# Norms summed as columns of tokens, the inverse spread by a product, the affine part shared by VectorE and ScalarE

## The chip, the cores and the metric

One core of a Trainium2 chip runs the whole program. The metric is the device time of one execution in microseconds (us), as the median of three runs. The engines named here are TensorE (PE in the profile, with its weight loads as PEld), VectorE (DVE), ScalarE (ACT), GpSimd (POOL) and SyncE (SP).

## The reference, cut to what matters

Two layers of a diffusion backbone run over 640 tokens (512 latent, 128 context) of width 1024. Six root-mean-square norms are part of it: one ahead of each mixer and each expert stage (four, with an affine part that differs between the two token groups), one over the 2048 inner features of the SSD mixer, and the final one.

```python
def rmsnorm(x, g):
    xf = x.astype(jnp.float32)
    xf = xf * lax.rsqrt(jnp.mean(xf * xf, axis=-1, keepdims=True) + EPS)
    return (xf * g.astype(jnp.float32)).astype(x.dtype)

def adaln(x, g, shift, scale):
    return rmsnorm(x, g) * (1 + scale) + shift
...
        hp = adaln(xp, norm_mix_g[i], mod_p[0], mod_p[1])
...
    y = rmsnorm(y.reshape(b, n, SSD_INNER) * jax.nn.silu(z.astype(f32)), norm_g)
...
    y_prompt = rmsnorm(xp, final_norm_g)
```

## The kernel before

Activations lie with features on the partitions: `k.x` is 128 partitions x 8 feature tiles (`KT`) x 640 tokens (`T`), in fp32. Tokens form five blocks of 128 (`NC`), and two segments (`SEG`): 512 latent and 128 context tokens. `k.ps` is PSUM in four slots of 1024 fp32.

The program is a chain of phases. Each phase is a block in which every engine has its own short program, tied by semaphores; at its end the semaphores are cleared and all engines meet at a barrier (`Core.stage`). So no work of the next phase, and no load of it, starts ahead of the end of a norm.

`norm_phase` runs six times. ScalarE squares one feature tile after the other into two buffers (line 325). TensorE multiplies a 128x128 matrix of ones with each squared tile (`both`, lines 176 and 177: a piece of 512 tokens and one of 128), accumulating over the tiles, so that every partition holds the sum of every token. ScalarE takes the root of the 128x640 result (line 328) and VectorE its reciprocal (line 340). Then `finish` applies it.

For the four norms of `adaln_phase`, VectorE does all of `finish`: a small gain (line 377), eight products with the inverse root (line 380), sixteen multiply-adds by segment in place (line 384), and `split` (lines 364 and 366), which rounds the result to a high part and subtracts for a low part. `parts` says into which tiles: one pair of 640 tokens ahead of the mixers, two pairs (384 and 256 tokens) ahead of the expert stages. The SSD norm (line 950, 16 feature tiles) and the final norm (line 399) apply gain and inverse root in one VectorE instruction per tile. Each fp32 matmul shows in the trace as two matmul records and two weight loads.

Of the kernel before, what the change touches and what calls it, by code (L numbers as in the profile page):

```python
# [16 lines left out]
ALU = mybir.AluOpType  # L17
ACT = mybir.ActivationFunctionType
AX = mybir.AxisListType
F32 = mybir.dt.float32  # L20
# [4 lines left out]
P = 128  # L25
D = 1024
KT = D // P
CTX, LAT = 128, 512
T = CTX + LAT
NC = T // P  # L30
SEG = ((0, LAT), (LAT, T))
CTXC = NC - 1
DEPTH = 2
EPS = 1e-6
# [139 lines left out]
def both(nc, out, lhsT, rhs, start, stop):  # L174

    nc.tensor.matmul(out[:, 0:LAT], lhsT, rhs[:, 0:LAT], start=start, stop=stop)  # L176
    return nc.tensor.matmul(out[:, LAT:T], lhsT, rhs[:, LAT:T], start=start, stop=stop)  # L177
# [129 lines left out]
def norm_phase(k, name, src, tiles, finish, out_dram=None):  # L307


    nc = k.nc  # L310
    with ExitStack() as ctx:
        sb, sem = k.stage(ctx, name)
        sq, rms, rstd = sb("squares", [P, 2, T]), sb("rms", [P, T]), sb("rstd", [P, T])
        epsc = sb("eps", [P, 1])
        squared, summed, rooted, normed, stored = (sem(s) for s in ("squared", "summed", "rooted", "normed", "stored"))
        eps_set = sem("eps_set")
        block = ctx.enter_context(nc.Block())
        out = k.ps[:, 0, 0:T]

        @block.scalar  # L320
        def _(act):
            for t in range(tiles):
                if t >= 2:
                    act.wait_ge(summed, t - 1)
                nc.scalar.activation(sq[:, t % 2], src[:, t], ACT.Square).then_inc(squared, 1)  # L325
            act.wait_ge(summed, tiles)
            act.wait_ge(eps_set, 1)
            nc.scalar.activation(rms[:], out, ACT.Sqrt, scale=1.0 / (tiles * P), bias=epsc[:]).then_inc(rooted, 1)  # L328

        @block.tensor  # L330
        def _(pe):
            for t in range(tiles):
                pe.wait_ge(squared, t + 1)
                both(nc, out, k.c("ones"), sq[:, t % 2], t == 0, t == tiles - 1).then_inc(summed, 1)

        @block.vector
        def _(dve):
            nc.vector.memset(epsc[:], EPS).then_inc(eps_set, 1)
            dve.wait_ge(rooted, 1)
            nc.vector.reciprocal(rstd[:], rms[:])  # L340
            dve.drain()  # L341
            finish(dve, rstd)
            dve.drain()  # L343
            dve.sem_inc(normed, 1)

        @block.sync
        def _(sp):
            sp.wait_ge(normed, 1)
            if out_dram is not None:
                sp.dma_start(out_dram, k.h[:]).then_inc(stored, 16)  # L350
                sp.wait_ge(stored, 16)
# [10 lines left out]
def split(nc, engine, hi, lo, src):  # L362

    nc.vector.tensor_copy(hi, src)
    engine.drain()
    nc.vector.tensor_tensor(lo, src, hi.bitcast(F32), ALU.subtract)


def adaln_phase(k, layer, half, parts=None):


    nc = k.nc
    with ExitStack() as ctx:
        gain = ctx.enter_context(nc.sbuf_tensor(f"adaln_gain{layer}{half}", [P, KT, 2], F32))

        def finish(dve, rstd):
            nc.vector.scalar_tensor_tensor(gain[:], k.mod[:, layer, 3 * half + 1], 1.0, k.gains[:, 2 * half + layer],
                                           ALU.add, ALU.mult)
            for t in range(KT):
                nc.vector.tensor_tensor(k.h[:, t], k.x[:, t], rstd[:], ALU.mult)  # L380
            dve.drain()
            for t in range(KT):
                for g, (a, b) in enumerate(SEG):
                    nc.vector.tensor_scalar(k.h[:, t, a:b], k.h[:, t, a:b], gain[:, t, g:g + 1],
                                            k.mod[:, layer, 3 * half, t, g:g + 1], ALU.mult, ALU.add)
            if parts is not None:
                dve.drain()
                for hi, lo, a, b in parts:
                    split(nc, dve, hi[:], lo[:], k.h[:, :, a:b])

        norm_phase(k, f"adaln{layer}{half}", k.x, KT, finish)


def final_phase(k):
    nc = k.nc

    def finish(dve, rstd):
        for t in range(KT):
            nc.vector.scalar_tensor_tensor(k.h[:, t], k.x[:, t], k.gains[:, 2 * DEPTH, t, 0:1], rstd[:],  # L399
                                           ALU.mult, ALU.mult)  # L400

    norm_phase(k, "final", k.x, KT, finish, out_dram=k.dram["y"])
# [140 lines left out]
def mixer_input(k, ctx, layer):  # L543

    return [ctx.enter_context(k.nc.sbuf_tensor(f"mixer_in{layer}_{n}", [P, KT, T], F32R)) for n in ("hi", "lo")]
# [379 lines left out]
def ssd_mixer(k):  # L925
    nc = k.nc
    with ExitStack() as ctx:
        y = ctx.enter_context(nc.sbuf_tensor("ssd_y", [P, SINNER // P, T], F32))
        with ExitStack() as inner:
            stats = inner.enter_context(nc.sbuf_tensor("ssd_stats_all", [P, 5, NC, 2 * SH], F32))  # L930
            parts = mixer_input(k, inner, 0)
            with ExitStack() as whole:
                k.hidden(whole, "ssd_in")
                adaln_phase(k, 0, 0, [(*parts, 0, T)])
                ssd_steps_phase(k, stats)
            ssd_groups_phase(k, parts, stats, y)
        gain = ctx.enter_context(nc.sbuf_tensor("ssd_gain", [P, SINNER // P], F32))
        with ExitStack() as inner:
            _, sem = k.stage(inner, "ssd_gain")
            got = sem("loaded")  # L940
            block = inner.enter_context(nc.Block())

            @block.sync
            def _(sp):
                sp.dma_start(gain[:], k.dram["ssd_norm"]).then_inc(got, 16)
                sp.wait_ge(got, 16)

        def finish(dve, rstd):
            for t in range(SINNER // P):
                nc.vector.scalar_tensor_tensor(y[:, t], y[:, t], gain[:, t:t + 1], rstd[:], ALU.mult, ALU.mult)  # L950

        norm_phase(k, "ssd_norm", y, SINNER // P, finish)
        out_projection_phase(k, "ssd_out", k.dram["ssd_w_out"], y, SINNER // P, 0)
# [1297 lines left out]
```

## Time and profile before

| what | value |
|---|---|
| median of 3 runs | 6015.25 us (6010.32 to 6016.29) |
| the profiled execution | 6037.57 us, its span 6035.8 us |
| TensorE matmul busy | 4678.0 us (78%), 28258 records |
| VectorE busy | 4238.1 us (70%) |
| ScalarE busy | 1687.7 us (28%) |
| mean granted TensorE clock | 0.887 |

Most of the span is the two dense expert stages. The norms are short stretches between them, in which one engine works at a time; the share of busy time over the span says little of them, so they are read by their own stretches of the timeline. The clock is given as a share of 2.4 GHz: 1.00 is the upper level, 0.50 is 1.2 GHz.

### The profile page before, as it was taken

What the parts mean: (1) busy time and instruction counts of PE and PEld (TensorE: products, weight loads), DVE (VectorE), ACT (ScalarE), POOL (GpSimd) and SP (SyncE); (2) the same over time, 40 slices, a digit from 0 to 9 for tenths busy, and PEclk for the clock granted to TensorE, in tenths of its full rate; (3) what the DMA queues carried; (4) which work ended last, traced back from release to release, by engine and by line L of the source; (5) the groups of instructions that cost most, each with busy time, mean ns of one, the idle gap of its engine ahead of it and who ended that gap; (6) DMA issues with size and microseconds to landing.
All of it is one profiled execution on the core that took longest, in us unless ns stands there. A gap on an engine that the chain in (4) does not pass through costs nothing. (4 is left out here: it accounts for less than half of the span.)

```text
span 6035.8 us, 80931 instructions
## 1 busy us (share of the span) xinstructions
PE 4678.0 (78%) x28258; PEld 4253.8 (70%) x28258; DVE 4238.1 (70%) x8062; ACT 1687.7 (28%) x2272; POOL 853.7 (14%) x548
## 2 busy tenths in 40 slices
PE   4667776766369999998677778777766469999998
PEld 3557676666358988997667667666766359899896
DVE  0455555359869999998555555655449869999998
ACT  0122222212443333333221112222112343333333
POOL 0000000001013333332000000000001013333332
PEclk8688888887689999999799889888987679999999
DMA  8101100101179999996000000000101179999996
GB/s 370 38 11 39 39 29 18 56 24 39 84 298 380 401 392 391 407 399 252 31 25 25 22 13 22 25 20 25 58 24 39 77 289 389 400 401 400 398 407 259
DMA packets 287044, 1058.96 MB, mean 175 GB/s; under 512 B 24176, under 2 KB 130928, under 8 KB 214256
## 3 DMA queue, kind: packets, MB, share of 16 engines
q0 software_dynamic: 73728, 536.90, 22.1%
q1 hardware_dynamic: 176240, 385.02, 17.4%
q10 hardware_dynamic: 36864, 134.23, 5.7%
q8 instruction: 130, 2.13, 0.1%
q14 instruction: 82, 0.67, 0.0%
HBM read 998.92 MB, written 57.15 MB: 175 GB/s over the span
## 5 line engine op out<-in xcount | busy, mean ns | idle before, releaser
L1923 POOL DMA_INDIRECT dense_ring<-in_peer_uv,rows x512 | 768.2, 1500 | 1842.5 <-DVE dense_total L2053 1246.2
L1937 PE MATMUL psum<-peer_in_hi,dense_u_hi 128*128 128x384 f32 x2048 | 691.4, 338 | 71.8 <-DVE dense_u_lo L2035 71.7
L1937 PE MATMUL psum<-peer_in_hi,dense_u_lo 128*128 128x384 f32 x2048 | 690.3, 337 | 0.0
L1937 PE MATMUL psum<-peer_in_lo,dense_u_hi 128*128 128x384 f32 x2048 | 688.9, 336 | 0.0
L2053 DVE SCALAR_TENSOR_TENSOR dense_total<-dense_ring,dense_scaled,dense_total 128x1024 f32<-128x1024 f32 x508 | 628.9, 1279 | 0.1
L2040 DVE SCALAR_TENSOR_TENSOR dense_ring<-dense_ring,tokens 128x1024 f32<-128x1024 f32 x512 | 623.3, 1217 | 0.0
L1948 PE MATMUL psum<-dense_v_hi,dense_a_hi 128*128 128x512 f32 x1536 | 599.7, 390 | 19.3 <-DVE dense_a_lo L2069 19.1
L1948 PE MATMUL psum<-dense_v_hi,dense_a_lo 128*128 128x512 f32 x1536 | 603.0, 393 | 0.0
L1948 PE MATMUL psum<-dense_v_lo,dense_a_hi 128*128 128x512 f32 x1536 | 602.6, 392 | 0.0
L1627 POOL TENSOR_TENSOR top_w_lo<-top_w,top_w_hi 128x1024 fp32r<-128x1024 f32 x32 | 85.3, 2684 | 3271.5 <-ACTq L1594 3271.5
L1937 PEld LDWEIGHTS psum<-peer_in_hi,dense_u_hi 128*128 128x128 f32 x2048 | 387.1, 189 | 85.8 <-DVE dense_u_lo L2035 76.3
L2035 DVE TENSOR_TENSOR dense_u_lo<-dense_u,dense_u_hi 128x1024 fp32r<-128x1024 f32 x256 | 313.6, 1225 | 182.0 <-ACT dense_u_hi L1989 177.3
L1989 ACT CAST dense_u_hi<-dense_u 128x1024 fp32r<-128x1024 f32 x256 | 269.7, 1054 | 464.1 <-DVE dense_v_lo L2067 248.9
L1937 PEld LDWEIGHTS psum<-peer_in_lo,dense_u_hi 128*128 128x128 f32 x2048 | 386.8, 189 | 9.5
L1937 PEld LDWEIGHTS psum<-peer_in_hi,dense_u_lo 128*128 128x128 f32 x2048 | 386.5, 189 | 0.0
L1948 PEld LDWEIGHTS psum<-dense_v_hi,dense_a_hi 128*128 128x128 f32 x1536 | 288.8, 188 | 79.5 <-DVE dense_v_lo L2067 24.5
L1948 PEld LDWEIGHTS psum<-dense_v_hi,dense_a_lo 128*128 128x128 f32 x1536 | 288.6, 188 | 61.0
L1948 PEld LDWEIGHTS psum<-dense_v_lo,dense_a_hi 128*128 128x128 f32 x1536 | 288.6, 188 | 55.3
L2067 DVE TENSOR_TENSOR dense_v_lo<-dense_v,dense_v_hi 128x1024 fp32r<-128x1024 f32 x256 | 311.7, 1218 | 2.6 <-ACT dense_v_hi L2004 2.3
L2008 ACT CAST dense_a_hi<-dense_gelu 128x384 fp32r<-128x384 f32 x256 | 131.6, 514 | 584.7 <-DVE dense_gelu L2065 584.6
L191 PE MATMUL psum<-mixer_in_hi,gdn_w_hi 128*128 128x320 f32 x768 | 182.0, 319 | 118.1 <-DVE gdn_w_lo L359 118.1
L2004 ACT CAST dense_v_hi<-dense_v 128x1024 fp32r<-128x1024 f32 x256 | 266.8, 1042 | 8.5 <-DMA dense_v<-in_peer_uv 8.1
(358 smaller groups left out, 9754.3 us busy)
## 6 DMA issues: line engine op xcount, KB each, us to landing
dense_u<-in_peer_u SPq DMA_DIRECT2D x256, 512.0 KB, 9.3
dense_v<-in_peer_uv ACTq DMA_DIRECT2D x256, 512.0 KB, 9.0
mod_w<-in_w_mod SPq DMA_DIRECT2D x24, 2048.0 KB, 16.4
gate_matrix<-gate_stage SPq DMA_DIRECT2D x12, 4096.0 KB, 11.2
dense_g<-gate_matrix SPq DMA_DIRECT2D x128, 384.0 KB, 12.7
gdn_w<-in_gdn_w_in SPq DMA_DIRECT2D x48, 512.0 KB, 3.3
ssd_w<-in_ssd_w_in SPq DMA_DIRECT2D x40, 512.0 KB, 3.3
top_w<-in_peer_w_q SPq DMA_DIRECT2D x32, 512.0 KB, 3.7
```

The costliest lines, as they stand in the source:

```text
L191: last = nc.tensor.matmul(out[:, b], lhsT, rhs[:, b * BANKED:(b + 1) * BANKED], start=start and n == 0, stop=stop and n == 2)
L1627: nc.gpsimd.tensor_tensor(wlo[:, s].rearrange("p k n -> p (k n)"), w[:, s].rearrange("p k n -> p (k n)"), whi[:, s].rearrange("p k n -> p ...
L1923: nc.gpsimd.indirect_dma_start(out=ring[:, s % RING], out_offset=None, in_=uv_dram, in_offset=bass.IndirectOffsetOnAxis(ap=rows[:, s // NG ...
L1937: last = nc.tensor.matmul(out, w[:, b, cut], parts[x][:, kt], start=(kt == 0 and m == 0), stop=(kt == KT - 1 and m == 2))
L1948: last = nc.tensor.matmul(ps[:, 1 + c, cut], a[:, b, c * P:(c + 1) * P], w[:, b, cut], start=(first and m == 0), stop=(final and m == 2))
L1989: nc.scalar.copy(uhi[:, b], u[:, b]).then_inc(uhi_ready, 1)
L2004: nc.scalar.copy(vhi[:, b], v[:, b]).then_inc(vhi_ready, 1)
L2008: nc.scalar.copy(ahi[:, b], gelu[:, b]).then_inc(ahi_ready, 1)
L2035: nc.vector.tensor_tensor(ulo[:, b], u[:, b], uhi[:, b].bitcast(F32), ALU.subtract).then_inc(u_split, 1)
L2040: nc.vector.scalar_tensor_tensor(ring[:, r, 0:D], ring[:, r, 0:D], 1.0, tokens[:, c], ALU.mult, ALU.mult, accum_out=found[:, q, c:c + 1]). ...
L2053: nc.vector.scalar_tensor_tensor(total[:, c], ring[:, r, D:2 * D], scaled[:, q, c:c + 1], total[:, c], ALU.mult, ALU.add).then_inc(summed, 1)
L2067: nc.vector.tensor_tensor(vlo[:, b], v[:, b], vhi[:, b].bitcast(F32), ALU.subtract).then_inc(v_split, 1)
```

## The change

The sums are made the other way round. Each block of 128 tokens of the squared tile is now the weight operand, and one column of ones is moved through it: five matmuls with one output column per feature tile, each into its own PSUM column. VectorE adds the columns of the tiles (128x5), ScalarE takes the root of 128x5, VectorE its reciprocal. Five matmuls with a column of that as a repeated weight operand, against the identity, spread the inverse over the partitions as a 128x640 tile in PSUM, which `finish` reads.

In `adaln_phase`, VectorE multiplies by gain and inverse root in one instruction per segment, ScalarE adds the shift and writes the high part, and VectorE writes the low part three feature tiles later. The SSD norm and the final norm keep their loops; they only read the inverse from PSUM.

```diff
-        out = k.ps[:, 0, 0:T]
+        sums, rstd = k.ps[:, 0, 0:tiles * NC], k.ps[:, 1, 0:T]
...
-            act.wait_ge(summed, tiles)
-            act.wait_ge(eps_set, 1)
-            nc.scalar.activation(rms[:], out, ACT.Sqrt, scale=1.0 / (tiles * P), bias=epsc[:]).then_inc(rooted, 1)
+            act.wait_ge(totalled, 1)
+            nc.scalar.activation(rms[:], rms[:], ACT.Sqrt, scale=1.0 / (tiles * P), bias=epsc[:]).then_inc(rooted, 1)
+            finish("act", act, rstd, scaled, hi_ready)
...
                 pe.wait_ge(squared, t + 1)
-                both(nc, out, k.c("ones"), sq[:, t % 2], t == 0, t == tiles - 1).then_inc(summed, 1)
+                for c in range(NC):
+                    last = nc.tensor.matmul(sums[:, t * NC + c:t * NC + c + 1], sq[:, t % 2, chunk(c)],
+                                            k.c("ones")[:, 0:1], start=True, stop=True)
+                last.then_inc(summed, 1)
+            pe.wait_ge(inverted, 1)
+            for c in range(NC):
+                last = nc.tensor.matmul(rstd[:, chunk(c)], rms[:, c:c + 1].to_broadcast([P, P]), k.c("ident"),
+                                        start=True, stop=True)
+            last.then_inc(spread, 1)
...
+            dve.wait_ge(summed, tiles)
+            nc.vector.tensor_reduce(rms[:], sums.rearrange("p (t c) -> p c t", c=NC), axis=AX.X, op=ALU.add
+                                    ).then_inc(totalled, 1)
             dve.wait_ge(rooted, 1)
-            nc.vector.reciprocal(rstd[:], rms[:])
-            dve.drain()
-            finish(dve, rstd)
+            nc.vector.reciprocal(rms[:], rms[:]).then_inc(inverted, 1)
+            dve.wait_ge(spread, 1)
+            finish("dve", dve, rstd, scaled, hi_ready)
...
+            if which == "act":
+                for t in range(KT):
+                    engine.wait_ge(scaled, t + 1)
+                    for g, (a, b) in enumerate(SEG):
+                        nc.scalar.activation(k.h[:, t, a:b], k.h[:, t, a:b], ACT.Identity,
+                                             bias=k.mod[:, layer, 3 * half, t, g:g + 1])
+                    engine.drain()
+                    for hi, lo, a, b in parts:
+                        nc.scalar.copy(hi[:, t], k.h[:, t, a:b])
+                    engine.drain()
+                    engine.sem_inc(hi_ready, 1)
+                return
+
+            def low(t):
+                engine.wait_ge(hi_ready, t + 1)
+                for hi, lo, a, b in parts:
+                    nc.vector.tensor_tensor(lo[:, t], k.h[:, t, a:b], hi[:, t].bitcast(F32), ALU.subtract)
...
-            for t in range(KT):
-                nc.vector.tensor_tensor(k.h[:, t], k.x[:, t], rstd[:], ALU.mult)
-            dve.drain()
+            engine.drain()
             for t in range(KT):
                 for g, (a, b) in enumerate(SEG):
-                    nc.vector.tensor_scalar(k.h[:, t, a:b], k.h[:, t, a:b], gain[:, t, g:g + 1],
-                                            k.mod[:, layer, 3 * half, t, g:g + 1], ALU.mult, ALU.add)
-            if parts is not None:
-                dve.drain()
-                for hi, lo, a, b in parts:
-                    split(nc, dve, hi[:], lo[:], k.h[:, :, a:b])
+                    nc.vector.scalar_tensor_tensor(k.h[:, t, a:b], k.x[:, t, a:b], gain[:, t, g:g + 1], rstd[:, a:b],
+                                                   ALU.mult, ALU.mult)
+                engine.drain()
+                engine.sem_inc(scaled, 1)
+                if t >= 3:
+                    low(t - 3)
+            for t in range(KT - 3, KT):
+                low(t)
```

The first place is TensorE in the first norm, ahead of the SSD mixer (`adaln_squares` are the squared tiles, `consts` holds ones and identity). Before, behind the last product of the modulation, one feature tile takes these two instructions, and eight such pairs follow each other:

```order
L286 MATMUL psum<-consts,mod_rows 128x8 x24
L238 UNCONDITIONAL_BRANCH
L330 UNCONDITIONAL_BRANCH
L176 MATMUL psum<-adaln_squares,consts 128x512
L177 MATMUL psum<-adaln_squares,consts 128x128
```

With the change, TensorE has at the same place:

```order
L286 MATMUL psum<-consts,mod_rows 128x8 x24
L238 UNCONDITIONAL_BRANCH
L334 UNCONDITIONAL_BRANCH
L339 MATMUL psum<-consts,adaln_squares 128x1 x40
L344 MATMUL psum<-consts,adaln_rms 128x128 x5
L311 UNCONDITIONAL_BRANCH
```

Sixteen matmuls with 512 and 128 columns became forty with one column, and five with 128 columns follow, which wait for the reciprocal.

The second place is VectorE in the same norm (`ssd_in` is the normed tile, `mixer_in_hi` and `mixer_in_lo` its two parts). Before:

```order
L338 MEMSET adaln_eps 128x1
L340 RECIPROCAL adaln_rstd<-adaln_rms 128x640
L377 SCALAR_TENSOR_TENSOR adaln_gain<-modulation,norm_gains 128x16
L380 TENSOR_TENSOR ssd_in<-residual,adaln_rstd 128x640 x8
L384 TENSOR_SCALAR ssd_in<-ssd_in,adaln_gain,modulation 128x512
L384 TENSOR_SCALAR ssd_in<-ssd_in,adaln_gain,modulation 128x128
...
L364 CAST mixer_in_hi<-ssd_in 128x5120
L366 TENSOR_TENSOR mixer_in_lo<-ssd_in,mixer_in_hi 128x5120
```

With the change:

```order
L350 MEMSET adaln_eps 128x1
L353 TENSOR_REDUCE adaln_rms<-psum 128x5
L356 RECIPROCAL adaln_rms<-adaln_rms 128x5
L411 SCALAR_TENSOR_TENSOR adaln_gain<-modulation,norm_gains 128x16
L416 SCALAR_TENSOR_TENSOR ssd_in<-residual,adaln_gain,psum 128x512
L416 SCALAR_TENSOR_TENSOR ssd_in<-residual,adaln_gain,psum 128x128
...
L409 TENSOR_TENSOR mixer_in_lo<-ssd_in,mixer_in_hi 128x640
```

The reciprocal went from 640 columns to 5, one pass over the tile and the rounding left VectorE, and the subtraction comes tile by tile.

The third place is ScalarE in the same norm. Before, it is done after the root:

```order
L325 ACTIVATE adaln_squares<-residual 128x640 x8
L328 ACT_TABLE_LOAD
L328 ACTIVATE adaln_rms<-psum,adaln_eps 128x640
L311 UNCONDITIONAL_BRANCH
L591 UNCONDITIONAL_BRANCH
```

With the change, three instructions per feature tile follow, eight times (four per tile ahead of the expert stages, where the rounding is in two pieces):

```order
L329 ACTIVATE adaln_squares<-residual 128x640 x8
L331 ACT_TABLE_LOAD
L331 ACTIVATE adaln_rms<-adaln_rms,adaln_eps 128x5
L397 ACTIVATE ssd_in<-ssd_in,modulation 128x512
L397 ACTIVATE ssd_in<-ssd_in,modulation 128x128
L401 CAST mixer_in_hi<-ssd_in 128x640
```

No further table load stands between the root and these.

## Rows read from the trace of the kernel before

**Rows 1.** Timeline of the first norm: start us, us, engine line op.

```profile
159.17 2.08 PE L176 MATMUL psum<-adaln_squares,consts 128*128 128x512 f32 x2 [2.03 <-ACT adaln_squares L325]
...
170.65 0.38 PE L177 MATMUL psum<-adaln_squares,consts 128*128 128x128 f32 x2
...
171.07 0.79 ACT L328 ACTIVATE adaln_rms<-psum,adaln_eps 128x640 f32<-128x640 f32 x1
171.90 4.15 DVE L340 RECIPROCAL adaln_rstd<-adaln_rms 128x640 f32<-128x640 f32 x1 [13.41 <-ACT adaln_rms L328]
...
176.23 5.96 DVE L380 TENSOR_TENSOR ssd_in<-residual,adaln_rstd 128x640 f32<-128x640 f32 x8
182.28 5.79 DVE L384 TENSOR_SCALAR ssd_in<-ssd_in,adaln_gain,modulation 128x512 f32<-128x512 f32 x16
188.15 2.83 DVE L364 CAST mixer_in_hi<-ssd_in 128x5120 fp32r<-128x5120 f32 x1
191.45 5.49 DVE L366 TENSOR_TENSOR mixer_in_lo<-ssd_in,mixer_in_hi 128x5120 fp32r<-128x5120 f32 x1 [0.48 <-issue]
```

**Rows 2.** Windows, first sum matmul to root: us, five engines' busy (records), PEclk, DMA.

```profile
159.17:171.07 11.90, 11.87 (x32) 6.26 (x32) 0.00 (x0) 6.27 (x8) 0.00 (x0) 0.75 0.00 0
1076.67:1095.92 19.25, 19.22 (x64) 10.53 (x64) 0.00 (x0) 12.16 (x16) 0.00 (x0) 0.92 0.00 0
1244.03:1254.54 10.51, 10.47 (x32) 5.62 (x32) 0.00 (x0) 5.00 (x7) 0.00 (x0) 0.85 0.00 1
2846.70:2857.99 11.29, 11.25 (x32) 6.12 (x32) 0.00 (x0) 6.28 (x9) 0.00 (x0) 0.79 0.01 1
4425.61:4437.62 12.01, 11.98 (x32) 6.29 (x32) 0.00 (x0) 4.99 (x7) 0.00 (x0) 0.74 0.00 0
6005.24:6015.91 10.67, 10.63 (x32) 5.72 (x32) 0.00 (x0) 6.28 (x8) 0.00 (x0) 0.84 0.00 0
```

**Rows 3.** Windows: first norm's sums, then lines 286, 580 and 989.

```profile
158.40:165.20 6.80, 6.03 (x10) 3.04 (x11) 0.06 (x1) 2.81 (x4) 0.00 (x0) 0.51 0.00 0
165.20:171.00 5.80, 5.80 (x23) 3.23 (x21) 0.00 (x0) 4.23 (x5) 0.00 (x0) 1.00 0.00 0
146.70:157.20 10.50, 10.38 (x48) 10.32 (x48) 0.00 (x0) 0.00 (x0) 0.00 (x0) 0.50 0.00 0
202.40:219.70 17.30, 17.28 (x80) 17.14 (x80) 0.00 (x0) 0.25 (x1) 0.00 (x0) 0.50 0.00 0
2886.80:2904.10 17.30, 17.26 (x80) 17.14 (x80) 0.00 (x0) 1.50 (x2) 0.00 (x0) 0.50 0.00 0
```

**Rows 4.** Windows: the affine part and split of the other three such norms.

```profile
1259.71:1280.31 20.60, 0.00 (x0) 0.00 (x0) 20.29 (x29) 0.00 (x0) 0.00 (x0) 0.50 0.00 0
2863.14:2883.44 20.30, 0.00 (x0) 0.00 (x0) 20.07 (x27) 0.00 (x0) 0.00 (x0) 0.50 0.00 0
4442.78:4463.39 20.61, 0.00 (x0) 0.00 (x0) 20.30 (x29) 0.00 (x0) 0.00 (x0) 0.50 0.00 0
```

**Rows 5.** Groups by shape (busy us, mean ns, idle before); the L2099 row is timeline.

```profile
L1690 DVE TENSOR_REDUCE top_total<-top_out 128x5 f32<-128x80 f32 x16 | 3.8, 238 | 2.3
L1692 DVE RECIPROCAL top_total<-top_total 128x5 f32<-128x5 f32 x16 | 3.1, 191 | 1.2
...
L799 ACT ACTIVATE ssd_y<-psum 128x640 f32 x16 | 11.3, 704 | 0.2
L1272 ACT ACTIVATE gdn_xi<-psum,gdn_eps 128x640 f32<-128x640 f32 x16 | 11.8, 792 | 0.1
L2008 ACT CAST dense_a_hi<-dense_gelu 128x384 fp32r<-128x384 f32 x256 | 131.6, 514 | 584.7 <-DVE dense_gelu L2065 584.6
L506 ACT CAST ssd_out_src_hi<-ssd_y 128x640 fp32r<-128x640 f32 x16 | 10.1, 721 | 0.0
...
2836.68 5.81 DVE L2099 SCALAR_TENSOR_TENSOR residual<-psum,modulation,residual 128x512 f32<-128x512 f32 x12 [0.36 <-PE psum L1975]
...
L380 DVE TENSOR_TENSOR ssd_in<-residual,adaln_rstd 128x640 f32<-128x640 f32 x8 | 6.0, 818 | 0.0
```

More of the change, by code:

```diff
@@ L312, in norm_phase, with chunk @@
         sb, sem = k.stage(ctx, name)
-        sq, rms, rstd = sb("squares", [P, 2, T]), sb("rms", [P, T]), sb("rstd", [P, T])
+        sq, rms = sb("squares", [P, 2, T]), sb("rms", [P, NC])
         epsc = sb("eps", [P, 1])
         squared, summed, rooted, normed, stored = (sem(s) for s in ("squared", "summed", "rooted", "normed", "stored"))
-        eps_set = sem("eps_set")
+        totalled, inverted, spread = sem("totalled"), sem("inverted"), sem("spread")
+        scaled, hi_ready = sem("scaled"), sem("hi_ready")
         block = ctx.enter_context(nc.Block())
-        out = k.ps[:, 0, 0:T]
+        sums, rstd = k.ps[:, 0, 0:tiles * NC], k.ps[:, 1, 0:T]
+        def chunk(c):
+            return slice(c * P, (c + 1) * P)
         @block.scalar
@@ L333, in _ @@
                 pe.wait_ge(squared, t + 1)
-                both(nc, out, k.c("ones"), sq[:, t % 2], t == 0, t == tiles - 1).then_inc(summed, 1)
+                for c in range(NC):
[7 more added lines that the diff above has]
+            last.then_inc(spread, 1)
         @block.vector
         def _(dve):
-            nc.vector.memset(epsc[:], EPS).then_inc(eps_set, 1)
+            nc.vector.memset(epsc[:], EPS)
+            dve.drain()
+            dve.wait_ge(summed, tiles)
+            nc.vector.tensor_reduce(rms[:], sums.rearrange("p (t c) -> p c t", c=NC), axis=AX.X, op=ALU.add
+                                    ).then_inc(totalled, 1)
             dve.wait_ge(rooted, 1)
-            nc.vector.reciprocal(rstd[:], rms[:])
-            dve.drain()
-            finish(dve, rstd)
+            nc.vector.reciprocal(rms[:], rms[:]).then_inc(inverted, 1)
+            dve.wait_ge(spread, 1)
+            finish("dve", dve, rstd, scaled, hi_ready)
             dve.drain()
@@ L374, in adaln_phase, with finish @@
         gain = ctx.enter_context(nc.sbuf_tensor(f"adaln_gain{layer}{half}", [P, KT, 2], F32))
-        def finish(dve, rstd):
+        def finish(which, engine, rstd, scaled, hi_ready):
+            if which == "act":
[14 more added lines that the diff above has]
+                    nc.vector.tensor_tensor(lo[:, t], k.h[:, t, a:b], hi[:, t].bitcast(F32), ALU.subtract)
             nc.vector.scalar_tensor_tensor(gain[:], k.mod[:, layer, 3 * half + 1], 1.0, k.gains[:, 2 * half + layer],
                                            ALU.add, ALU.mult)
-            for t in range(KT):
-                nc.vector.tensor_tensor(k.h[:, t], k.x[:, t], rstd[:], ALU.mult)
-            dve.drain()
+            engine.drain()
             for t in range(KT):
                 for g, (a, b) in enumerate(SEG):
-                    nc.vector.tensor_scalar(k.h[:, t, a:b], k.h[:, t, a:b], gain[:, t, g:g + 1],
-                                            k.mod[:, layer, 3 * half, t, g:g + 1], ALU.mult, ALU.add)
-            if parts is not None:
-                dve.drain()
-                for hi, lo, a, b in parts:
-                    split(nc, dve, hi[:], lo[:], k.h[:, :, a:b])
+                    nc.vector.scalar_tensor_tensor(k.h[:, t, a:b], k.x[:, t, a:b], gain[:, t, g:g + 1], rstd[:, a:b],
[6 more added lines that the diff above has]
+                low(t)
         norm_phase(k, f"adaln{layer}{half}", k.x, KT, finish)
@@ L395, in final_phase, with finish @@
     nc = k.nc
-    def finish(dve, rstd):
+    def finish(which, engine, rstd, scaled, hi_ready):
+        if which == "act":
+            return
         for t in range(KT):
@@ L946, in _, with finish @@
                 sp.wait_ge(got, 16)
-        def finish(dve, rstd):
+        def finish(which, engine, rstd, scaled, hi_ready):
+            if which == "act":
+                return
             for t in range(SINNER // P):
```

## The prediction

> **What bounds the kernel now.** The page comes first: TensorE is busy for 78% of the span and VectorE for 70%, but that is a mean over stages, and the change touches six short ones. So I read the timeline of the first norm next [rows 1]. There one engine works at a time, and the next phase starts behind a barrier, so each microsecond of a norm is one of the kernel, in either direction. The norm has three parts. From 159.17 to 171.07 us TensorE works without a gap on the sums, with ScalarE's squares beside it. From there to 176.23 the root (0.79 us) and the reciprocal over 640 columns (4.15 us) run one after the other. Then VectorE alone does the affine part and the split until 196.94.
>
> The windows give the same stretches of the other norms. The sums last 10.5 to 12.0 us in the five norms of eight tiles and 19.25 us in the SSD norm of sixteen, TensorE being busy all through [rows 2]. The affine parts of the other three last 20.60, 20.30 and 20.61 us [rows 4]. The last view is the granted clock [rows 3]: the sums begin at 0.51 and are at 1.00 for their second half. That rise is what I follow into the change.
>
> **Part 1, the sums.** Before, a tile moves 640 columns through a matrix of ones, and TensorE shows four records for it. The change moves one column through each of five 128x128 weight blocks: five fp32 matmuls, hence ten records with ten weight loads. So a norm of eight tiles has 80 records, the SSD norm 160.
>
> The trace has three stretches of this kind, with a new 128x128 fp32 weight block for each matmul and few moved columns: line 286 (8 columns, 48 records), line 580 (64 columns, 80 records) and line 989 (32 columns, 80 records). They take 10.38, 17.28 and 17.26 us of TensorE time, which is 0.216 us per record whatever the columns, so the weight load sets the pace. In all three the granted clock is 0.50 from beginning to end, the 1.2 GHz level, though TensorE is busy without a gap for up to 17.3 us [rows 3]. In line 580 it is busy for longer than in any norm of eight tiles and does not rise; the sums of before rise within 6 us. One moved column is nearer to 8 columns than to 512, so I take 0.216 us per record and clock 0.50 for the whole stretch. 80 records are 17.3 us, 160 are 34.6.
>
> Against the stretches of before [rows 2] this loses 17.3 - 11.90 = 5.4, 34.6 - 19.25 = 15.35, 17.3 - 10.51 = 6.8, 17.3 - 11.29 = 6.0, 17.3 - 12.01 = 5.3 and 17.3 - 10.67 = 6.6 us: **45.5 us in all**. ScalarE's squares, of which eight are busy for 6.27 us within 11.90 [rows 2], stay hidden, since a tile now takes TensorE 2.16 us. The nearest rows leave 0.216 as the upper price; the lower is 0.108, if the clock doubled at once.
>
> **Part 2, from the sums to the inverse.** Before it is 176.23 - 171.07 = 5.16 us, the small gain instruction included [rows 1]. After: a reduction to 128x5 (0.24, line 1690), a root of 128x5 (0.19 as line 1692, and 0.09 for its pointer operand, which is the difference between lines 1272 and 799), a reciprocal of 128x5 (0.19), all in [rows 5], and then the spread: five fp32 matmuls, ten records of 0.216 and some 0.2 us for the last to land, 2.36 us. Four hand-overs at about 0.04 us (171.86 to 171.90 between root and reciprocal [rows 1]) add 0.16, and the gain instruction with a drain behind it 0.26. That is 3.5 us, a gain of 1.65. In the SSD and final norms, without the gain instruction, it is 5.07 against 3.24. Four times 1.65 and twice 1.83 make **10.3 us gained**. A weight operand that repeats one column is nowhere in the trace. Bounds: at half the time the spread gives 1.1 us more per norm, at double 2.2 us less.
>
> **Part 3, the affine part.** VectorE's share per tile is a pair of scalar-tensor-tensor instructions with a PSUM operand, 5.81 us for six such pairs on line 2099, or 0.97 us, and a subtraction of 640 columns, 0.82 as line 380 [rows 5]; with a drain, some 1.9 us. ScalarE's share: casts of 384 and 640 columns at 0.514 and 0.721 give 0.81 ns per column, so 0.62 and 0.31 us for 512 and 128; a pointer operand adds 0.09 to each [rows 5]. Neighbours overlap by 0.08 (eight of line 380 take 5.96 us [rows 1] at 0.818 each [rows 5]), so the pair takes 1.03. Then a drain, 0.08 (the gap between lines 384 and 364 [rows 1]), the cast 0.72, a second drain 0.08 and 0.03 for the signal: 1.94 us per tile. With two casts (0.51 and 0.41) it is 2.06.
>
> So ScalarE is the later of the two. VectorE runs three tiles ahead before it waits for a high part, so the waits fall at the end only. The part lasts 1.1 us until the first tile is handed over, eight times 1.94, and the last subtraction (0.87 with its hand-over): 17.5 us ahead of the mixers, 18.5 ahead of the expert stages. Before it was 20.7 and 20.3, and 20.6 twice [rows 1, 4]. Gains 3.2, 2.8, 2.1, 2.1: **10.2 us gained**. Bounds: without the pointer's 0.09 us, 1.4 us more per norm; and if ScalarE needs 2.4 us per tile, nothing. A loss here is excluded short of that, since no engine has to stand still for the other while the lag is three tiles.
>
> The SSD and final loops read the inverse from PSUM instead of SBUF; I put that at nothing, as the pairs of line 2099 read PSUM at 0.97 us for 640 columns in two pieces. The new semaphores add no instruction to the clearing. The next phase's loads are issued behind the barrier as before, and TensorE has then been idle for over 15 us in both kernels, so it starts at 0.50 either way.
>
> **Sum.** 45.5 - 10.3 - 10.2 = 25 us longer. The durations come from one execution of 6037.57 us (span 6035.8), 22 us above the median of 6015.25; none of the stretches depends on what differs between them, so I add the 25 us to the median: **6040 us**.
>
> **Rivals.** Rival A, faster: the long run of back-to-back records does raise the clock, as in the sums of before, and the weight loads then run at 0.108 us per record. The sum stretch would cost what it cost before (a tile takes ten records of 0.108, 1.08 us, and before 1.0 to 1.1 us at clock 1.00 [rows 3]). Then only the gains stay, 20.5 us, and up to 6.5 more if the spread runs at the upper level too: 5988 to 5995 us. It decides from the point where over half of the records run at the upper level. For it: TensorE is never idle in the stretch. Against it: lines 286, 580 and 989, where it was not idle either.
>
> The Trainium skill (TensorE: Matmul & The Clock Gate, Part 1, "What's actually happening") says that the array is throttled by default and that sustained TensorE busyness releases it. By that rule rival A would hold. The trace does not agree with it for lines 580 and 989, which stay at 0.50 over 17.3 us of unbroken busyness.
>
> Rival B, slower still: the affine part gains nothing, because ScalarE's tile takes 2.4 us or the two engines hold each other up, and the spread takes up to twice its time. That is 10 us, and up to 6 more: 6050 to 6057 us. For it: no row shows the in-place activation with drains. Against it: each term has a near row.
>
> Rival C, no difference: the records run closer together than 0.216 us with one column only. 560 records at 0.18 instead take 20 us off, which leaves 5 us, 6020. Against it: 8 and 64 columns show the same 0.216.
>
> **How the numbers follow.** The forecast has 0.62 (6030 to 6049), rival B 0.20, rival A 0.10, rival C 0.08. A measurement of this kernel can tell about 0.2%, 12 us, from no change: the forecast and B are slower by more, 0.82; C is within, 0.08; A is faster, 0.10. Leaving out A and C, the range runs from 6029 (gains at their upper bounds, 10 us more) to 6056 (rival B).
>
> **What would show it.** In the profile after, the one-column matmuls of a norm should take 17.3 us at clock 0.50, and 34.6 in the SSD norm; from the last of them to the first scaled tile 3.5 us; the affine part 17.5 and 18.5 us, with ScalarE busy almost all through and the last subtraction waiting for it. A clock of 1.00 in the sums would make the forecast wrong by more than all else; an affine part of 20 us or more, or a spread of over 4 us, would show rival B.

## The result

| | before | changed |
|---|---|---|
| median of six runs | 6015.77 us (6010.32 to 6020.36) | 6043.69 us (6029.39 to 6050.08) |
| profiled execution, and its span | 6037.57, 6035.8 us | 6050.08, 6048.3 us |
| mean granted TensorE clock | 0.887 | 0.876 |

The changed kernel is slower: ratio 1.0044, interval 1.0031 to 1.0057, or 28 us (19 to 34). The forecast was 6040 us, 25 more than before.

The page of the changed kernel hardly shows it. Its first part has TensorE 73 us busier and its weight loads 102 us, VectorE 46 us less busy and ScalarE 46 us more:

```profile
PE 4751.5 (79%) x28654; PEld 4356.0 (72%) x28654; DVE 4192.2 (69%) x8072; ACT 1733.8 (29%) x2384; POOL 862.6 (14%) x548
```

The timeline of the first norm shows where (start us, us, engine line op; it answers to [rows 1]):

```profile
158.46 1.36 ACT L329 ACTIVATE adaln_squares<-residual 128x640 f32<-128x640 f32 x2 [134.46 <-PEq L155]
...
159.25 17.23 PE L339 MATMUL psum<-consts,adaln_squares 128*128 128x1 f32 x80 [2.03 <-ACT adaln_squares L329]
...
176.52 0.20 DVE L353 TENSOR_REDUCE adaln_rms<-psum 128x5 f32<-128x40 f32 x1 [17.94 <-PE psum L339]
176.75 0.30 ACT L331 ACTIVATE adaln_rms<-adaln_rms,adaln_eps 128x5 f32<-128x5 f32 x1 [2.47 <-DVE adaln_rms L353]
177.09 0.19 DVE L356 RECIPROCAL adaln_rms<-adaln_rms 128x5 f32<-128x5 f32 x1 [0.37 <-ACT adaln_rms L331]
...
177.33 2.50 PE L344 MATMUL psum<-consts,adaln_rms 128*128 128x128 f32 x10 [0.85 <-DVE adaln_rms L356]
...
180.14 4.38 DVE L416 SCALAR_TENSOR_TENSOR ssd_in<-residual,adaln_gain,psum 128x512 f32<-128x512 f32 x8
181.21 1.01 ACT L397 ACTIVATE ssd_in<-ssd_in,modulation 128x512 f32<-128x512 f32 x2 [4.16 <-DVEq L418]
182.29 0.72 ACT L401 CAST mixer_in_hi<-ssd_in 128x640 fp32r<-128x640 f32 x1
...
196.75 0.82 DVE L409 TENSOR_TENSOR mixer_in_lo<-ssd_in,mixer_in_hi 128x640 fp32r<-128x640 f32 x1 [1.40 <-ACTq L402]
```

The sums last 17.27 us until the reduction starts, where they were 11.90. From there to the first scaled tile it is 3.62 us instead of 5.16, and the affine part ends after 17.43 us instead of 20.71. The windows give TensorE and its clock for the sums of all norms, as [rows 2] did (five busy times with records, then PEclk, DMA share and GB/s; the third norm in two pieces):

```profile
159.25:176.48 17.23, 17.23 (x80) 17.14 (x80) 0.00 (x0) 6.28 (x8) 0.00 (x0) 0.50 0.00 1
1076.42:1110.71 34.29, 34.29 (x160) 34.20 (x160) 0.00 (x0) 12.16 (x16) 0.00 (x0) 0.50 0.00 0
1255.42:1257.80 2.38, 2.38 (x20) 2.38 (x20) 0.00 (x0) 1.31 (x2) 0.00 (x0) 0.90 0.03 7
1257.80:1270.92 13.12, 13.12 (x62) 13.03 (x62) 0.00 (x0) 3.68 (x5) 0.00 (x0) 0.50 0.00 0
2858.46:2875.69 17.23, 17.23 (x80) 17.14 (x80) 0.00 (x0) 6.28 (x8) 0.00 (x0) 0.50 0.01 1
4442.37:4459.59 17.22, 17.22 (x80) 17.14 (x80) 0.00 (x0) 4.99 (x7) 0.00 (x0) 0.50 0.00 1
6012.88:6030.11 17.23, 17.22 (x80) 17.14 (x80) 0.00 (x0) 6.28 (x8) 0.00 (x0) 0.50 0.00 0
```

The clock stands at 0.50, the 1.2 GHz level, though TensorE has no gap for 17 and 34 us. Only the third norm begins at the upper level. Its first 17 records, one column each like all others, take 1.88 us there at a clock of 1.00, or 0.111 us each; then the clock falls in the middle of unbroken work, and the other 63 run at 0.50.

Reading the six norms of a trace from first square to last result, and cutting each at the reduction (or the root, where there is none) and at the first scaled tile, gives this account, in us summed over the six. The fourth row also holds the first square of each norm (0.79 us) and the SSD and final loops:

| stretch | before | changed | difference | forecast |
|---|---|---|---|---|
| first sum matmul to end of the sums | 75.6 | 118.9 | +43.3 | +45.5 |
| from there to the first scaled tile | 30.8 | 21.2 | -9.6 | -10.3 |
| the four affine parts | 82.2 | 70.4 | -11.8 | -10.2 |
| the six norms in all | 212.6 | 234.4 | +21.8 | +25 |
| the rest of the span | 5823.2 | 5813.9 | -9.3 | 0 |

The change edits nothing in the rest of the span, and its difference cannot be read as an effect: in eight traces of this case it lies between 5784 and 5823 us, in no order that follows the norms. That spread is larger than most of the effects looked for, so each experiment is read by its norms first and by its whole time second.

The stretches of before come from one execution too. The same sums took 72.1 and 70.3 us instead of 75.6 in the two traces of an experiment that leaves them as they are (the affine part alone, below), because the clock stood at 1.00 earlier there: three of the stretches ran at it from the start and took 9.0 us. The loss in the sums is thus 43 to 49 us, and that of the six norms 22 to 27.

Each ratio below is to the kernel before, run beside the experiment: its median was 6036.27 us beside the second measurement of the affine part and beside the sums alone, and 6016.12 us beside the others.

### The profile page after: what moved, and what is told of

Same layout as the page of the kernel before. It is cut to its first block and busy times, and to the rows that moved or that the text cites. A ratio compares the mean times of both kernels' runs of the same rounds, so it can differ in the third digit from the quotient of the medians.

```text
span 6048.3 us, 81925 instructions
## 1 busy us (share of the span) xinstructions
PE 4751.5 (79%) x28654; PEld 4356.0 (72%) x28654; DVE 4192.2 (69%) x8072; ACT 1733.8 (29%) x2384; POOL 862.6 (14%) x548
## 3 DMA queue, kind: packets, MB, share of 16 engines
q1 hardware_dynamic: 176240, 385.02, 17.5%
## 5 line engine op out<-in xcount | busy, mean ns | idle before, releaser
L1961 POOL DMA_INDIRECT dense_ring<-in_peer_uv,rows x512 | 780.3, 1524 | 1827.6 <-DVE dense_total L2091 1231.9
L1975 PEld LDWEIGHTS psum<-peer_in_hi,dense_u_hi 128*128 128x128 f32 x2048 | 388.0, 189 | 80.1 <-DVE dense_u_lo L2073 70.4
```

The lines of the kernel that those rows point to most:

```text
L1961: nc.gpsimd.indirect_dma_start(out=ring[:, s % RING], out_offset=None, in_=uv_dram, in_offset=bass.IndirectOffsetOnAxis(ap=rows[:, s // NG ...
L1975: last = nc.tensor.matmul(out, w[:, b, cut], parts[x][:, kt], start=(kt == 0 and m == 0), stop=(kt == KT - 1 and m == 2))
```

## Experiments

The theory was the prediction's: a new weight block per matmul sets the pace, and in stretches that move few columns per block (8, 32 and 64 in [rows 3]) the clock stands at 0.50, so a block takes twice what it could. The main rival was that an fp32 weight block costs 0.216 us whatever the clock. The first 17 records of the third norm already speak against it; the first experiment tests it in all six norms.

**Moving 128 columns instead of one**, with the same weight blocks and the same records. The surplus columns fall on places that the next matmul overwrites.

```diff
+        wide = k.ps[:, 0, 0:tiles * NC + 128]
...
-                    last = nc.tensor.matmul(sums[:, t * NC + c:t * NC + c + 1], sq[:, t % 2, chunk(c)],
-                                            k.c("ones")[:, 0:1], start=True, stop=True)
+                    last = nc.tensor.matmul(wide[:, t * NC + c:t * NC + c + 128], sq[:, t % 2, chunk(c)],
+                                            k.c("ones")[:, 0:128], start=True, stop=True)
```

> The changed kernel with one edit: each sum matmul moves 128 columns of ones instead of one, with the same weight blocks, the same 80 (160) records and the same order; the surplus columns are overwritten by the next matmul. Theory (the weight loads run at 1.2 GHz because almost nothing is moved through the array, and rise when columns are moved): the granted clock rises within the stretch as in the kernel before, records go from 0.216 to 0.108 us apart, the five short stretches last 10.5 to 12.5 us instead of 17.3 and the SSD one 20 instead of 34.3; the spread at the upper level takes 1.3 instead of 2.5 us. In all some 43 + 7 us less than the changed kernel: about 5994 us, 22 below the kernel before. Rival (a new fp32 weight block costs 0.216 us whatever the clock, and the clock is only a sign): stretches stay at 17.3 us or grow, 6044 us or more.

The median was 5998.7 us, ratio to the kernel before 0.9972 (0.9954 to 0.9991), 17 us less (6 to 28). The windows of its first norm's sums, in two pieces, and of the beginning and the rest of the SSD norm's:

```profile
155.33:159.50 4.17, 4.17 (x23) 4.17 (x24) 0.00 (x0) 1.35 (x3) 0.00 (x0) 0.59 0.00 0
159.50:166.12 6.62, 6.62 (x60) 6.43 (x58) 0.00 (x0) 4.93 (x6) 0.00 (x0) 1.00 0.01 2
1063.32:1067.00 3.68, 3.68 (x18) 3.68 (x19) 0.00 (x0) 1.31 (x2) 0.00 (x0) 0.55 0.00 0
1067.00:1083.00 16.00, 16.00 (x144) 15.83 (x142) 0.00 (x0) 10.86 (x14) 0.00 (x0) 1.00 0.01 1
```

The clock rises to 1.00, and at that level 144 records take 16.00 us, 0.111 us each instead of 0.216. The short stretches last 10.7 to 12.0 us, the long one 19.74. Its spread, in a group by line (ns minimum, median, maximum), has weight loads of 190 ns where the changed kernel has 333; the ten records last 1.38 us instead of 2.50:

```profile
L345 PEld LDWEIGHTS psum<-consts,adaln_rms x40: 185/190/192, 167.0 to 4400.7; 128*128 128x128 f32 x40
```

The six norms take 183.4 us, 51.0 less than in the changed kernel, where 50 were expected. The rival has fallen: 128 times as many columns, and the same weight blocks take half the time.

**Moving 64 columns**, the same edit with 64.

> As the run with 128 moved columns, with 64 of them. By line 580 of the kernel before, which moved 64 columns per weight block and stayed at 0.50 for 17.3 us, the clock stays at 0.50 and the stretch at 17.3 us: 6044 us. If any moved column counts in proportion, the stretch shortens to 12 us or so at least in the long SSD norm.

One execution took 6035.73 us, which by itself tells nothing against executions of the kernel before that lie between 5994 and 6040 us beside it; the trace does. The windows of the first and the SSD norm's sums:

```profile
157.73:175.06 17.33, 17.32 (x80) 17.14 (x80) 0.00 (x0) 6.27 (x8) 0.00 (x0) 0.50 0.00 1
1075.15:1109.50 34.35, 34.35 (x160) 34.21 (x160) 0.00 (x0) 12.16 (x16) 0.00 (x0) 0.50 0.00 0
```

The clock stays at 0.50, and the stretches last 17.3 and 34.4 us, the first within 0.1 us of line 580 of the kernel before [rows 3] with the same 64 columns and 80 records. The six norms take 234.2 us against 234.4. So 64 columns leave these stretches as one column does, and 128 do not. Nothing between was tried.

**The affine part alone**, on the sums, root and reciprocal of before (the cut shows the edit of the kernel before).

```diff
-            finish(dve, rstd)
+            finish("dve", dve, rstd, scaled, hi_ready)
```

and `finish` as in the change, with `finish("act", ...)` behind ScalarE's root.

> The kernel before with only the affine part of the change (VectorE and ScalarE in turn, the inverse in SBUF); sums, root and reciprocal as before. Theory: the four affine parts last 17.1 to 17.9 us as in the changed kernel instead of 20.3 to 20.7, 11.8 us less in all: 6004 us. Rival (the affine part is only shorter because it reads the inverse from PSUM, or the hand-overs depend on the new sums): no gain, 6016 us.

The median was 6013.69 us, ratio 0.9995 (0.9979 to 1.0012): by the whole time this cannot be told from no change, nor from the 12 us expected. The trace tells it. Its first norm's affine part begins and ends with these rows of the timeline:

```profile
175.42 4.41 DVE L401 SCALAR_TENSOR_TENSOR ssd_in<-residual,adaln_gain,adaln_rstd 128x512 f32<-128x512 f32 x8
176.49 1.01 ACT L382 ACTIVATE ssd_in<-ssd_in,modulation 128x512 f32<-128x512 f32 x2 [5.61 <-DVEq L403]
...
191.71 0.82 DVE L394 TENSOR_TENSOR mixer_in_lo<-ssd_in,mixer_in_hi 128x640 fp32r<-128x640 f32 x1 [1.08 <-ACTq L387]
```

That is 17.11 us; the other three are 17.93, 17.41 and 17.93. Together 70.4, as in the changed kernel, with the inverse read from SBUF instead of PSUM. So it was measured again.

> The same kernel as in the run of the affine part alone, whose time could not be told from the kernel before while its affine parts were 3 us shorter each in the trace. If the trace is right, 11.5 us less than the kernel before (ratio 0.998), at the edge of what five rounds can tell; if the stages around the norms give it back, 1.000.

Ratio 0.9969 (0.9954 to 0.9985), 19 us less (9 to 28), the affine parts again 70.4 us in all. The affine part is a gain by itself, of 11.8 us in the stages. That the second interval's middle lies 7 us further is within it. The shorter sums of both traces (72.1 and 70.3 us) can be part of the whole time; the kernel before has one trace, so whether they are chance is not shown.

**The sums alone**, the changed kernel with the affine part of before on VectorE.

```diff
-        def finish(which, engine, rstd, scaled, hi_ready):
-            if which == "act":
-                for t in range(KT):
...
+        def finish(which, dve, rstd, scaled, hi_ready):
+            if which == "act":
+                return
```

and the rest of `finish` as before.

> The changed kernel with the affine part of the kernel before (VectorE alone, which reads the inverse from PSUM): the sums as columns and the spread are all that is changed. Theory (the parts add up): sums 43 us longer over the six norms, the way to the inverse 9.5 us shorter, the affine parts 20.3 to 20.7 us as before: 34 us over the kernel before, 6050 us, six norms 246 us in all against 212.6. Rival (the affine part of the change costs something that the column sums hide, so that the parts don't add up): 6038 us or less.

The median was 6055.5 us beside 6036.27, ratio 1.0032 (1.0017 to 1.0046): 19 us more (10 to 28). The six norms of its trace take 244.2 us, 31.6 more than before: sums 118.1 (+42.5), the way to the inverse 20.5 us (-10.3), affine parts 81.7 (-0.5). The stages come out as expected and add up with the affine part alone to within 2 us: 31.6 - 11.8 = 19.8, against 21.8 in the changed kernel. The whole time does not: 31.6 lies above the interval, and shorter sums of before would put it further above. The difference has to lie outside the traced norms, in the rest of the span (5808 us in this trace) or in executions without a trace; where, these runs don't show, and it stays open. The rival's low total (22 us over the kernel before, or less) was met, but its mechanism, an affine part that costs something behind the column sums, was not: the affine parts are as long as before.

**Adding the tiles up first.** If weight blocks at the lower clock are the cost, the remedy that does not lean on the clock is to need fewer of them. VectorE is idle during the squares, so it adds them up, and five one-column matmuls per norm remain; the reduction goes, and ScalarE takes the root of the five columns in PSUM.

```diff
-            for t in range(tiles):
-                pe.wait_ge(squared, t + 1)
-                for c in range(NC):
-                    last = nc.tensor.matmul(sums[:, t * NC + c:t * NC + c + 1], sq[:, t % 2, chunk(c)],
-                                            k.c("ones")[:, 0:1], start=True, stop=True)
-                last.then_inc(summed, 1)
+            pe.wait_ge(added, 1)
+            for c in range(NC):
+                last = nc.tensor.matmul(sums[:, c:c + 1], acc[:, chunk(c)], k.c("ones")[:, 0:1], start=True, stop=True)
+            last.then_inc(totalled, 1)
...
+            nc.vector.tensor_tensor(acc[:], sq[:, 0], sq[:, 1], ALU.add).then_inc(summed, 2)
+            for t in range(2, tiles):
+                dve.wait_ge(squared, t + 1)
+                dve.wait_ge(summed, t)
+                nc.vector.tensor_tensor(acc[:], acc[:], sq[:, t % 2], ALU.add).then_inc(summed, 1)
```

> The changed kernel with the tiles' squares added up by VectorE beside ScalarE's squares, so that only five one-column matmuls (ten records) follow per norm and the reduction goes. Theory (weight loads at the lower clock are what the sums cost): from the first square to the root some 1.4 + 7 x 0.9 + 2.4 = 10 us instead of 18.3, in the SSD norm 17.3 instead of 35.4: 59 us less than the changed kernel, about 5985 us, 30 below the kernel before. Rival (waiting between the adds eats it): over 1.3 us per add, 6010 us or more.

The median was 5969.01 us, ratio to the kernel before 0.9933 (0.9912 to 0.9953), 40 us less (28 to 53). This is the fastest kernel of the case. The timeline of its first norm:

```profile
160.16 0.83 DVE L351 TENSOR_TENSOR adaln_acc<-adaln_squares 128x640 f32<-128x640 f32 x1 [1.36 <-ACT adaln_squares L329]
...
161.79 5.47 DVE L355 TENSOR_TENSOR adaln_acc<-adaln_acc,adaln_squares 128x640 f32<-128x640 f32 x6 [0.80 <-ACT adaln_squares L329]
...
167.37 2.29 PE L339 MATMUL psum<-consts,adaln_acc 128*128 128x1 f32 x10 [9.92 <-DVEq L357]
169.71 0.27 ACT L332 ACTIVATE adaln_rms<-psum,adaln_eps 128x5 f32<-128x5 f32 x1 [2.23 <-PE psum L339]
```

From the first square at 158.69 to the root it is 11.02 us, one more than expected, since the second add starts 0.8 us after the first has ended (ScalarE's next square waits for the first add); in the SSD norm it is 18.44 us for 17.3. Ten records at the lower clock cost 2.3 us, little beside the 17.2 they replace. The six norms take 182.6 us: 30.0 less than before, within the interval of the whole time, and 51.8 less than in the changed kernel, where 59 were expected.

## Why the prediction was right

**The sums.** The step that decided it held: TensorE's records stayed 0.215 us apart (17.23 us for 80) at 0.50, with one column as with the 8, 32 and 64 of [rows 3]. Rival A would have had the clock rise within these stretches; the SSD norm's stayed at 0.50 for 34.29 us without a gap. The Trainium skill (TensorE: Matmul & The Clock Gate, Part 1, "What's actually happening") says that sustained busyness releases the throttle. The trace does not agree with it for these stretches. The term was 45.5 us and came out at 43.3. Of the 2.2 us that it was too large, 1.8 are the third norm, where "clock 0.50 for the whole stretch" was wrong: its first 20 records took 2.38 us at a mean clock of 0.90. The products of the SSD output projection had ended 3.1 us earlier at the upper level, and the clock was still up. In the kernel before, the same products ended as long ahead and the clock fell just before the sums, so its trace gave no sign of this; the prediction looked at the start of the first norm only. That the loss was within 2.2 us is in part luck: against the other two traces with the sums of before it is 47 and 49 us.

**From the sums to the inverse.** Forecast 3.5 us with the gain instruction, measured 3.62; the spread's 2.36 was 2.50 until its last column had landed, the root 0.30 for 0.28, the reduction 0.20 for 0.24. The weight operand that repeats one column costs what the others do at that clock: its loads take 333 ns at the median, as those of lines 286, 580 and 989. The gain was 9.6 us where 10.3 stood.

**The affine part.** 17.5 us were forecast ahead of the mixers and 17.43 and 17.11 measured; 18.5 ahead of the expert stages and 17.93 twice measured. The tile with two casts took 2.00 us instead of 2.06, and the one with a single cast 1.91 instead of 1.94, each piece being 0.01 to 0.02 us shorter. The 17.43 of the first norm have a break of 0.39 us on ScalarE ahead of the last rounding that the 17.11 do not have; no row says why. What bounds the part is as forecast. ScalarE works with no other break than hand-overs of about 0.1 us, and VectorE's last subtractions wait for it (timeline of the gated-DeltaNet norm):

```profile
2893.70 0.83 DVE L409 TENSOR_TENSOR mixer_in_lo<-gdn_in,mixer_in_hi 128x640 fp32r<-128x640 f32 x1 [0.87 <-ACTq L402]
2893.75 1.01 ACT L397 ACTIVATE gdn_in<-gdn_in,modulation 128x512 f32<-128x512 f32 x2
2894.83 0.72 ACT L401 CAST mixer_in_hi<-gdn_in 128x640 fp32r<-128x640 f32 x1
2895.61 0.83 DVE L409 TENSOR_TENSOR mixer_in_lo<-gdn_in,mixer_in_hi 128x640 fp32r<-128x640 f32 x1 [1.08 <-ACTq L402]
```

So rival B, for which nothing would have been gained here, did not occur. The SSD and final loops took 12.75 and 6.42 us with the inverse in PSUM, where they had taken 12.82 and 6.46: nothing, as forecast.

**The sum.** 43.3 - 9.6 - 11.8 = 21.9 us in the trace, 25 forecast, 28 (19 to 34) measured on the whole. Each term was within 2.2 us. The 6 us between the stages and the whole mean nothing: they are within the interval, the stages give up to 27 us with the shorter sums of before, and the rest of the span differs by up to 39 us between traces. Rival C, records closer than 0.216 us, was out by the first window.

Two bounds of the prediction do not follow from its own terms. A spread of twice its time is 2.2 us per norm, so 13 us and not the 6 of rival B; and the gains at their upper bounds (six times 1.1, four times 1.4) are 12 us more, not 10. What was measured came near neither.

## What to carry to other kernels

Before turning a sum so that the data become the weight operand, count weight blocks against moved columns. Here, at the upper level, a tile takes TensorE about 1.1 us in either form (ten records of 0.111 us, or a piece of 512 and one of 128 columns); the difference is that the form with a single moved column ran nearly all of it at the lower clock. Stretches elsewhere in the same trace that were busy but moved little told at which clock the new one would run; the busy share did not. And where the column form is wanted for its short root and reciprocal, another engine can add the tiles up first, so that the products are needed once.

## What was not expected of the hardware

Matmuls that move columns which nobody needs made the kernel faster: with 128 columns per weight block instead of one the same 160 records of the SSD norm took 19.74 us instead of 34.29, since the granted clock went from 0.50 to 1.00; with 64 it stayed at 0.50 and the stretch at 34.35 us. And in the third norm of the changed kernel the clock fell from 1.00 to 0.50 about 2 us into unbroken work, after a pause of 3.1 us ahead of it, and did not come back in the more than 13 us that were left.
